# Splitting the up block ahead of the down product's additions, and a last down product that goes from PSUM into the residual

## The edit

- In the FFN, both engines split "up" of the next pair before VectorE adds the down product; block gate 1 is split before the first activation.
- facc of the pairs before the last goes into the residual while the last up product runs; the last down product goes from PSUM into the residual, and TensorE's wait for a free bank is on that.
- At the launch the modulation blocks, the filter's spectrum, the split of win 0 and the sums of the second half of the filter stand in another order.
- In the attention three modulation blocks stand before the scores and between them.
- The last norm (before the experts) writes only the full values ht, no high and low parts.

```diff
@@ tensor, launch @@
             filter_taps(1)
+            even_modulation(2)
+            even_modulation(3)
             pe.wait_ge(c_filt, 32)
             filter_spectrum(0, (0, 1))
-            even_modulation(2)
-            filter_spectrum(0, (2,))
+            even_modulation(4)
             pe.wait_ge(c_even, 32)
             norm_mean(0, ssum0, xsq[:, KT - 1], T, 7, 104)
-            even_modulation(3)
+            filter_spectrum(0, (2,))
+            even_modulation(5)
+            norm_wide(0, T, 3)
             filter_spectrum(0, (3, 4))
-            norm_wide(0, T, 3)
-            for i in (4, 5, 6):
-                even_modulation(i)
+            even_modulation(6)
             pe.wait_ge(setup, 2)
             filter_l1(0)
-            filter_l1(1)
             even_modulation(7)
             even_columns(0)
...
+            filter_l1(1)
             filter_spectrum(1, range(5))
@@ tensor, ffn_down @@
-                    pe.wait_ge(ff_added, 8 * pair + (d + 2 if d >= 3 else 4))
+                    if pair == FF_PAIRS - 1 and d >= 3:
+                        pe.wait_ge(res_done, KT + d - 2)
+                    else:
+                        pe.wait_ge(ff_added, 8 * pair + (d + 2 if d >= 3 else 4))
@@ tensor, attention @@
+            modulation("oda", 2 * UNIT, 7)
+            modulation("oda", 2 * UNIT + 1, 7)
             scores(0)
+            modulation("oda", 2 * UNIT + 2, 7)
             scores(1)
-            for i in range(2 * UNIT, 3 * UNIT):
-                modulation("oda", i, 7)
+            for i in range(3, UNIT):
+                modulation("oda", 2 * UNIT + i, 7)
@@ scalar, launch @@
             filter_abs(0)
-            for n in range(3):
-                filter_copy(n)
+            filter_copy(0)
+            filter_copy(1)
             act.wait_ge(setup, 2)
             norm_root(0, T, 7, 104)
-            filter_copy(3)
-            filter_copy(4)
-            filter_abs(1)
+            for n in range(2, 5):
+                filter_copy(n)
+            through("win", 0)
             even_rows(0)
-            norm_scale(0, sq0, T, 0, emod, 0, also=lambda d: through("win", 0) if d == 0 else None)
+            norm_scale(0, sq0, 0, emod, 0, also=lambda d: filter_abs(1) if d == KT - 1 else None)
@@ scalar, FFN @@
+            through("gate", 1)
             act.wait_ge(used, ORDER["gate", 0] + 1)
             silu(0)
             split_a(0)
-            through("gate", 1)
             for r in range(FF_PAIRS - 1):
-                through("down", r)
+                through("up", r + 1)
                 act.wait_ge(used, ORDER["gate", r + 1] + 1)
                 silu(r * 2 + 2)
-                through("up", r + 1)
-                through(*(("gate", r + 2) if r + 2 < FF_PAIRS else ("down", r + 1)))
+                through(*(("gate", r + 2) if r + 2 < FF_PAIRS else ("oin", 0)))

                 split_a(r * 2 + 2)
             through("oin", 1)
@@ scalar, last norm @@
             norm_root(3, L, 4, 0)
-            norm_scale(3, sq, L, O_MOE, omod, 24, full=ht)
@@ vector, launch @@
             norm_reciprocal(0, T)
+            through("win", 0)
             even_mod(0)
...
-            norm_dve(0, xin, sq0, 3, T, emod, 0, also=lambda d: through("win", 0) if d == 1 else None)
+            norm_dve(0, xin, sq0, 3, emod, 0)
@@ vector, FFN @@
+            def residual_down(d, src):
+
+                for h in range(2):
+                    at = slice(h * L, (h + 1) * L)
+                    m = vv.scalar_tensor_tensor(out=res[:, d, at], in0=src[:, at], scalar=emod[:, 40 + d, h:h + 1],
+                                                in1=res[:, d, at], op0=ALU.mult, op1=ALU.add)
+                return m
+
             odd_mod(0, 7)
+            through("gate", 1)
             activate(0, ORDER["up", 0] + 1)
-            through("gate", 1)
             for r in range(FF_PAIRS - 1):
-                through("down", r)
+                through("up", r + 1)
                 add_down(r, ORDER["down", r] + 1)
-                through("up", r + 1)
-                through(*(("gate", r + 2) if r + 2 < FF_PAIRS else ("down", r + 1)))
+                if r == FF_PAIRS - 2:
+                    dve.wait_ge(ff_added, 8 * (FF_PAIRS - 1) + 4)
+                    for d in range(KT):
+                        m = residual_down(d, facc[:, d])
+                    own.step(m)
+                through(*(("gate", r + 2) if r + 2 < FF_PAIRS else ("oin", 0)))
                 activate(r + 1, ORDER["up", r + 1] + 1)

-            def residual_down(d):
-
-                dve.wait_ge(ff_added, 8 * (FF_PAIRS - 1) + 4 + d + 1)
-                for s in range(2):
...
-                m.then_inc(res_done, 1)
-                if d in (2, KT - 1):
-                    through("oin", 0 if d == 2 else 1)
-
+            through("oin", 1)
             dve.wait_ge(oa_read, 1)
             gains(omod, 0, "o_norm1", 2)
-            add_down(FF_PAIRS - 1, ORDER["down", FF_PAIRS - 1] + 1, also=residual_down)
+            for d in range(KT):
+                dve.wait_ge(*((ff_d, 7 * (FF_PAIRS - 1) + d + 1) if d < KT - 1 else
+                              (used, ORDER["down", FF_PAIRS - 1] + 1)))
+                residual_down(d, ps[4 + d % 3][:]).then_inc(res_done, 1)
@@ vector, last norm @@
+            def norm_last(n, bank):
+                dve.wait_ge(n_wide, n + 1)
+                for d in range(KT + 1):
+                    if d < KT:
+                        vv.scalar_tensor_tensor(out=ht[:, d], in0=res[:, d, 0:L], scalar=gain[:, n, d, 0:1],
+                                                in1=ps[bank][:, 0:L], op0=ALU.mult, op1=ALU.mult).then_inc(ht_scaled, 1)
+                    if d:
+                        dve.wait_ge(ht_scaled, d)
+                        vv.tensor_scalar(ht[:, d - 1], ht[:, d - 1], omod[:, 23 + d, 0:1], None,
+                                         ALU.add).then_inc(n_h, 1)
...
-            norm_dve(3, res, sq, 5, L, omod, 24, full=ht)
+            norm_last(3, 5)
```

More of the change, by code:

```diff
@@ L339, in build @@
         n_ready = sem("n_ready")
+        ht_scaled = sem("ht_scaled")
         w_ps = sem("w_ps")
@@ L1113, in norm_root, with norm_scale @@
                                      bias=eps[:]).then_inc(n_root, 1)
-            def norm_scale(n, sqb, width, h_free, mod, shift, full=None, also=None):
+            def norm_scale(n, sqb, h_free, mod, shift, also=None):
                 act.wait_ge(used, h_free) if h_free else None
@@ L1118, in norm_scale @@
                     act.wait_ge(n_h, 8 * n + d + 1)
[L1119 to L1125, removed]
+                    for s in range(2):
+                        at = slice(s * L, (s + 1) * L)
+                        m = nc.scalar.activation(hhi[:, d, at], sqb[:, d % 2, at], ACT.Identity,
+                                                 bias=mod[:, shift + d, s:s + 1])
                     m.then_inc(n_hi, 1)
@@ L1207, in _ @@
             norm_root(1, T, 5, 0)
-            norm_scale(1, sq, T, ORDER["gate", 0], emod, 24)
+            norm_scale(1, sq, ORDER["gate", 0], emod, 24)
             odd_rows(0)
@@ L1235, in _ @@
             norm_root(2, T, 4, 0)
-            norm_scale(2, sq, T, ORDER["down", FF_PAIRS - 1] + 1, omod, 0)
+            norm_scale(2, sq, ORDER["down", FF_PAIRS - 1] + 1, omod, 0)
             odd_rows(1)
@@ L1464, in norm_reciprocal, with norm_dve @@
                 vv.reciprocal(rinv[:, 0:width // P], root[:, 0:width // P]).then_inc(n_inv, 1)
-            def norm_dve(n, src, sqb, bank, width, mod, shift, full=None, also=None):
+            def norm_dve(n, src, sqb, bank, mod, shift):
                 dve.wait_ge(n_wide, n + 1)
-                halves = [slice(s * L, (s + 1) * L) for s in range(width // L)]
+                halves = [slice(s * L, (s + 1) * L) for s in range(2)]
                 def lo(d):
                     dve.wait_ge(n_hi, 8 * n + d + 1)
[L1473 to L1480, removed]
+                    for s, at in enumerate(halves):
+                        m = vv.scalar_tensor_tensor(out=hlo[:, d, at], in0=sqb[:, d % 2, at],
+                                                    scalar=mod[:, shift + d, s:s + 1],
+                                                    in1=hhi[:, d, at].bitcast(F32), op0=ALU.add, op1=ALU.subtract)
                     m.then_inc(n_ready, 1)
                 for d in range(KT):
-                    h = sqb[:, d % 2, 0:width] if full is None else full[:, d, :]
                     if d >= 2:
@@ L1487, in norm_dve @@
                     for s, at in enumerate(halves):
[L1488 to L1492, removed]
+                        m = vv.scalar_tensor_tensor(out=sqb[:, d % 2, at], in0=src[:, d, at],
+                                                    scalar=gain[:, n, d, s:s + 1], in1=ps[bank][:, at],
+                                                    op0=ALU.mult, op1=ALU.mult)
                     m.then_inc(n_h, 1)
@@ L1495, in norm_dve @@
                         lo(d - 1)
```

(28 more changed lines are left out.)

## The computation

```python
def even_layer(x, ctx, mod_x, mod_c, ...):
    def run(s, mod):
        sh1, sc1, g1, sh2, sc2, g2 = mod
        p = modulate(s, norm1, sh1, sc1) @ w_in
        y_h = hyena_mix(p[..., :3 * HY_WIDTH], ...)
        y_f = fourier_mix(p[..., 3 * HY_WIDTH:])
        s = s + g1 * (jnp.concatenate([y_h, y_f], axis=-1) @ w_out)
        return s + g2 * swiglu(modulate(s, norm2, sh2, sc2), ffn_wg, ffn_wu, ffn_wd)
```

## The kernel as it stood

| what | us |
|---|---|
| median of 3 runs (range) | 1977.76 (1977.72 to 1978.04) |
| the profiled execution: time, span | 1980.77, 1978.9 |
| TensorE busy in the span | 1860.8 (94%) |
| VectorE busy in the span | 1335.1 (67%) |
| ScalarE busy in the span | 1001.9 (51%) |
| first matmul of the block win 0 begins at | 57.94 |
| TensorE busy in 400 to 500 | 91.06 |
| addition of the last down product to facc, one tile | 0.68 to 0.69 |
| its tile into the residual (L1646, two halves) | 0.88, or 1.92 beside GpSimd's sum |
| first matmul of the oin blocks begins at | 760.26 |
| last norm on VectorE (L1488 to L1474) | 920.71 to 930.69 |
| first matmul of the experts begins at | 953.42 |

### Profiler output for the unedited kernel

How to read it: one execution, slowest core, us unless ns; L and a number is a source line. 1 busy time by engine, 2 the same in 40 slices (tenths; PEclk the granted TensorE clock), 3 DMA queues, 4 the chain that set the end, 5 groups by cost and what they waited for, 6 DMA issues and landing times.

```text
span 1978.9 us, 23035 instructions
## 1 busy us (share of the span) xinstructions
PE 1860.8 (94%) x8862; PEld 1491.1 (75%) x8862; DVE 1335.1 (67%) x1207; ACT 1001.9 (51%) x895; POOL 75.2 (4%) x71
## 2 busy tenths in 40 slices
PE   7899898989989978888999999999999999999997
PEld 3677786777777756757788888888888888888886
DVE  3544934343343365855888888888888888888887
ACT  2422423211211223353667777776777776776764
POOL 3000320000000010002000000000000000000000
PEclk9899998999999997988899999999999999999999
DMA  8443345122212216341699998999989889999894
GB/s 331 175 181 149 123 175 211 66 74 97 85 64 106 85 64 264 132 192 49 251 351 342 354 365 330 345 344 360 352 328 367 343 336 355 339 356 348 344 357 153
DMA packets 68566, 477.07 MB, mean 241 GB/s; under 512 B 7531, under 2 KB 9036, under 8 KB 11548
## 3 DMA queue, kind: packets, MB, share of 16 engines
q1 hardware_dynamic: 66176, 469.79, 62.9%
q0 software_dynamic: 1264, 4.20, 0.6%
q10 hardware_dynamic: 1068, 2.29, 0.4%
HBM read 475.20 MB, written 1.05 MB: 241 GB/s over the span
## 4 chain that ended last, share of the span: by engine, by line
PE 89%; DVE 6%; issue 1%; DMA 1%; ACT 1%; POOL 0%; ACTq 0%; SPq 0%; DVEq 0%
PE ps L510 11%; PE ps L964 11%; PE ps L966 10%; PE ps L965 10%; PE ps L512 10%; PE ps L511 10%; PE ps L994 5%; PE ps L995 5%; PE ps L996 5%; DVE wlo L1397 2%; PE ps L932 2%; PE ps L528 1%; PE ps L982 1%; DMA raw<-w_oda 1%; PE ps L567 1%
## 5 line engine op out<-in xcount | busy, mean ns | idle before, releaser
L1397 DVE TENSOR_TENSOR wlo<-raw,whi 128x2048 fp32r<-128x2048 f32 x397 | 903.0, 2289 | 166.1 <-ACT whi L1045 165.2
L1045 ACT ACTIVATE whi<-raw 128x2048 fp32r<-128x2048 f32 x397 | 755.0, 1917 | 224.4 <-PE ps L966 98.9
L964 PE MATMUL ps<-whi,ghi 128*128 128x512 f32 x896 | 359.2, 401 | 1.7 <-DVE glo L1855 1.6
L966 PE MATMUL ps<-whi,glo 128*128 128x512 f32 x896 | 354.1, 395 | 0.0
L965 PE MATMUL ps<-wlo,ghi 128*128 128x512 f32 x896 | 353.9, 395 | 0.0
L510 PE MATMUL ps<-hhi,whi 128*128 128x512 f32 (+1 forms) x784 | 299.7, 382 | 45.1 <-DVE wlo L1397 45.0
L511 PE MATMUL ps<-hlo,whi 128*128 128x512 f32 (+1 forms) x784 | 294.6, 376 | 0.0
L512 PE MATMUL ps<-hhi,wlo 128*128 128x512 f32 (+1 forms) x784 | 294.4, 375 | 0.0
L510 PEld LDWEIGHTS ps<-hhi,whi 128*128 128x128 f32 x784 | 154.4, 197 | 84.8 <-DVE wlo L1397 49.6
L966 PEld LDWEIGHTS ps<-whi,glo 128*128 128x128 f32 x896 | 169.2, 189 | 39.6
L964 PEld LDWEIGHTS ps<-whi,ghi 128*128 128x128 f32 x896 | 169.3, 189 | 38.2 <-issue 1.8
(11 more groups left out here) (283 smaller groups left out, 1756.0 us busy)
## 6 DMA issues: line engine op xcount, KB each, us to landing
raw<-w_moe SPq DMA_DIRECT2D x337, 1024.0 KB, 5.7
raw<-w_ffn SPq DMA_DIRECT2D x33, 1024.0 KB, 5.5
raw<-w_ada SPq DMA_DIRECT2D x24, 1024.0 KB, 6.2
raw<-w_oda SPq DMA_DIRECT2D x24, 1024.0 KB, 5.3
raw<-w_in SPq DMA_DIRECT2D x10, 1024.0 KB, 7.0
raw<-w_oin SPq DMA_DIRECT2D x9, 1024.0 KB, 11.2
raw<-w_out SPq DMA_DIRECT2D x4, 1024.0 KB, 4.8
raw<-w_oout SPq DMA_DIRECT2D x4, 1024.0 KB, 7.0
```

The source lines that it names most:

```text
L964: mm(ps[bank][:], ghi[:, k], w[0], start=(k == 0), stop=False)
L966: m = mm(ps[bank][:], glo[:, k], w[0], start=False, stop=(k == KT - 1))
L1045: return nc.scalar.activation(dst, src, ACT.Copy, scale=scale)
L1397: vv.tensor_tensor(wlo[:, at % SPLIT], raw[:, slot], whi[:, at % SPLIT].bitcast(F32), ALU.subtract).then_inc(raw_free[slot], 1)
```

## Measured

Change in run time: -3.4%.

The kernel after takes 1910.78 us (median of 4 runs, 1908.84 to 1911.3) against 1977.9 us (4 runs, 1977.72 to 1978.18) in the same comparison: 67.1 us less, a ratio of 0.966 with a 95% interval of 0.9648 to 0.9672.

What follows compares the result with a forecast made beforehand. The prediction took TensorE to bound the FFN, with "up" split only after the down product's last addition. Its terms, 50 + 7 + 12 + 4 + 3 + 3 = 79 us off 1977.8, gave 1899 us, range 1888 to 1918.

Steps and rivals of the forecast that it cites:

- The up gap, 10 x 5.0 us: FFN, before each up product: splitting "up" during the gate product takes 5.0 us from each of ten pairs, 50 us.
- New waits elsewhere: FFN, gate product: VectorE has room, as activation, two splits and their waits need about 9 of 10.9 us.
- The way to the other side: FFN: each pair waits before its down product by more than the 5 us won, about 1985 us; slower: chance 0.02.
- Gate 1, 7 us: FFN, before gate 1: 6.5 us of TensorE idling go with the split ahead of the first activation, 7 with slower matmuls.
- The end of the FFN, 12 us: FFN's end: one-step addition from PSUM, earlier "oin" 1 split, shorter w_oda wait, last activation about 1 us later; 12 us.
- The attention, 4 us: Attention: the 8.10 us wait for w_oda shrinks by 4 us.
- The launch, 3 us less: Launch: TensorE no longer waits for GpSimd's filter sums ahead of the first block; part comes back behind it; 3 us.
- The last norm, 3 us: Last norm, before the experts: doing it without its split gives 3 us.

## Review

### Why the prediction was right in its direction and range, and 12 us too good

Forecast were 79 us off, 1899 us with a range of 1888 to 1918; measured were 67.1 us off, 1910.8 us. **The main cause is the one forecast: TensorE no longer waits for the split of the up block behind VectorE's additions. With the splits of the up block moved ahead and nothing else changed, the kernel took 1929.49 us against 1979.45 us, 50.0 us less.** Point by point:

- *The up gap, 10 x 5.0 us.* Right, in place and size. In the traces of the kernels before and after, nine pairs differ by 43.7 us (2.9 us ahead at the addition of down 0, 46.6 us at that of down 9), 4.85 us each. The forecast took the cost as 3.0 us of idle time and 2 us of slow matmuls behind it. With the split left late and each gap only filled with 11 unused matmuls the kernel took 1960.34 us against 1979.45, 19.1 us less: that is the clock's part, shown by itself. The Trainium skill, "TensorE: Matmul & The Clock Gate", Part 1, lists an idle state of 1.2 GHz and a busy one of 2.4 GHz and calls the slow one the default that activity releases. The spacings of 0.43 and 0.23 us behind and far from the gap, and the filled gap without a 0.43 in it, agree.
- *New waits elsewhere.* The forecast said that VectorE has room for the split during the gate product. TensorE is busy 100.00 us of the window from 400 to 500, so it has. The way to the other side that was named (down products that wait) didn't happen.
- *Gate 1, 7 us.* Place right, size wrong: 4.4 us (1.5 us behind at the first matmul of gate 0, 2.9 ahead at the first addition). The wait shrank from 6.26 to 2.48 us and didn't go, and about eight matmuls behind it still run slowly. The forecast read only where the split stands relative to the activation. In front of it VectorE's program has odd_mod(0, 7), which waits for a product that TensorE does at the end of the gate and up products. The chain of waits of the kernel after shows it:

```profile
334.20 0.81 PE ps L541 x8
...
335.03 0.04 DVE omod L1452
...
335.14 2.29 DVE wlo L1400
```

  The split could only begin at 335.14, when TensorE had nothing else to do.
- *The end of the FFN, 12 us.* Right: from the first matmul of down 10 to the oin blocks 38.5 us became 26.6, 11.9 less. The forecast's terms were a cheaper addition, an earlier split of the oin blocks and a later activation. The last activation is late by 0.65 us (TensorE's wait before down 10 went from 2.82 to 3.47 us), where 1 was forecast. With the tail changed alone the kernel took 1964.05 us against 1979.45, 15.4 us less; with only the order of the tail's splits changed, 3.4 us less. So most of it is the cheaper residual; the wait for w_oda, which the forecast named beside it, was the smaller part. Of the 11.94 us with which that load stands in the chain of waits, TensorE itself had sat idle for only 3.35.
- *The attention, 4 us.* 2.9 us in the two traces (from 65.9 to 68.8 ahead), but no run changes the attention alone, and that is less than this piece varies with its code unchanged: from its first product to the transposes behind the last load it takes 22.5 us in the kernel before, 20.0 to 24.0 in the five runs that leave its code as it was, and 19.6 in the kernel after. So the term is neither shown nor refuted. The step was that the wait for the w_oda loads shrinks. The sum of TensorE's waits for them hardly did: 2.29 and 1.20 us before, 0.49 and 2.92 after. What went is the wait between the two groups of scores, which a modulation block now fills. The kernel before:

```profile
841.20 3.67 PE L861 MATMUL ps<-kpad,qt 128*128 128x512 f32 x8 [3.18 <-DVE sc L1733]
```

  and the kernel after:

```profile
775.28 3.67 PE L866 MATMUL ps<-kpad,qt 128*128 128x512 f32 x8 [0.30 <-DVE sc L1744]
```

  The last load ends this piece in both. Before, it follows TensorE's use of two modulation blocks behind the scores, 6.1 us behind the end of VectorE's last split there (840.7), and lands in 8.10 us. After, three such blocks are used before the second group of scores, and the load begins 0.9 us behind the same split, right behind two others, and takes 10.43 us; it lands 2.9 us earlier, counted from the split. From the chain of waits of the kernel after:

```profile
775.67 10.43 DMA raw<-w_oda
```

- *The launch, 3 us less.* Wrong, and in its sign. The step was "TensorE no longer waits for GpSimd's filter sums; part comes back behind that block". All came back, and more. Ahead of the first product TensorE had waited only 0.90 us for those sums; most of what was won there came from the other wait, for the split of win 0, which was 6.47 us, and in its place stand 3.35 us of waiting for the norm. Behind that product TensorE now waits 3.50 us for the sums. The second product begins 2.3 us later in the kernel after, of which 0.6 us is the first table's later landing; with the launch changed alone it begins 1.7 us later, and the time was 1978.1 us against 1977.32 (ratio 0.9996 to 1.0015). The sums now start behind the norm's last tile, and the third of them takes 2.92 us where it took 0.99.
- *The last norm, 3 us.* Wrong: nothing. VectorE did get faster, from 1.24 to 0.65 us a tile, but TensorE needs 1.17 us a tile there for the router's products and the transposes, as it did before: from the first of them to the last it takes 8.4 us in both. It was the bound, hidden behind a VectorE of nearly the same pace. TensorE's timeline before:

```profile
924.59 0.86 PE L908 MATMUL ps<-rw,ht 128*128 128x8 f32 x4
925.30 0.67 PE L913 MATMUL ps<-ident,ht 128*128 128x128 f32 x2
925.76 0.86 PE L908 MATMUL ps<-rw,ht 128*128 128x8 f32 x4
```

  and after, with VectorE's next work:

```profile
855.18 0.86 PE L916 MATMUL ps<-rw,ht 128*128 128x8 f32 x4
855.89 0.67 PE L921 MATMUL ps<-ident,ht 128*128 128x128 f32 x2
856.35 0.86 PE L916 MATMUL ps<-rw,ht 128*128 128x8 f32 x4
...
860.84 0.24 DVE L1801 TENSOR_TENSOR lg<-ps,vec 128x8 f32<-128x8 f32 x2 [4.43 <-PE ps L916]
```

  VectorE has done its last tile at 855.3; behind two memsets it then sits idle for 4.43 us, until TensorE is through.

Between these places the trace of the kernel after gains another 5.1 us that nobody forecast (1.9 from oin 0 to oin 2, 1.4 until the scores, 1.8 behind the attention's loads). Some 3 of them don't come from the change: with only the launch changed, and so with the code of before in these places, the first two pieces took 20.3 and 50.8 us, against 22.2 and 51.9 in the trace of the kernel before and 20.3 and 50.5 in that of the kernel after. That is also why the medians differ by 3 us less than the spans: the profiled execution of before was 2.9 us over its median. The last 1.8 us, from 65.3 to 63.5, stay open; in the five runs that leave this code as it was the piece took 64.3 to 66.1 us.

Missed against the forecast were 4.7 us at the launch, 3 in the last norm, 2.6 at gate 1, 1.1 in the attention and 2.2 in the pairs, 13.6 us; 79 less these, plus the 2.1 us left of what came unasked, is 67.5, against 67.1 measured. That this adds up so well is partly luck, as single pieces of unchanged code differ by 1 to 2 us, and the one of the attention by 4. The misses all lie on one side; the range held because the term of 50 us, most of the sum, was right in its mechanism and its size.

### What to carry to other kernels

When the same wait stands in every turn of a loop, look in the program order of the engine that ends it for work that nobody waits for; moving a split across eight additions gave 50 us here, more than all else. Count such a gap twice, as idle time and as slow matmuls behind it, and read the second from the spacing of the matmuls. Before you price a faster step on one engine, measure the pace of its consumer in the same rows, and before you price an earlier step, read every wait that stands ahead of it in its engine's program: the two terms that brought nothing or less than nothing (norm, launch) and the one that came out too small (gate 1) failed at just that. And before you book 1 or 2 us of one trace to a change, look at the same piece in a run that leaves it alone.

### What the runs showed of the hardware

- VectorE's step into the residual took twice as long beside GpSimd's sums when both its tiles came from SBUF, and no longer when the large one came from PSUM. Two halves of a tile took 0.88 us alone and 1.89 to 1.92 us beside a whole sum of GpSimd with facc as the source; with a bank of PSUM as the source they took 0.88 us, GpSimd busy or not, and GpSimd's sum took 1.30 us instead of 1.50. The timelines of GpSimd at the tail, before:

```profile
736.43 1.50 POOL L1931 TENSOR_TENSOR ssum<-ssum,sq 128x512 f32<-128x512 f32 x1 [1.02 <-ACT sq L1108]
```

  and after:

```profile
680.19 1.30 POOL L1942 TENSOR_TENSOR ssum<-ssum,sq 128x512 f32<-128x512 f32 x1 [0.80 <-ACT sq L1116]
```

- In other places it was GpSimd that lost, while VectorE's split of a block, which also reads two tiles from SBUF, kept its time or nearly so. At the tail of the kernel before the split took 2.28 us and the sum beside it 2.59 instead of 1.50 (rows of both engines):

```profile
729.05 2.28 DVE L1397 TENSOR_TENSOR wlo<-raw,whi 128x2048 fp32r<-128x2048 f32 x1
729.87 2.59 POOL L1931 TENSOR_TENSOR ssum<-ssum,sq 128x512 f32<-128x512 f32 x1 [1.03 <-ACT sq L1108]
```

  At the launch the third sum of the filter's second half took 0.99 us in the kernel before, with VectorE idle. In the kernel after, and in the same way with the launch changed alone, it took 2.92 us beside a split of 2.48:

```profile
67.31 2.48 DVE L1400 TENSOR_TENSOR wlo<-raw,whi 128x2048 fp32r<-128x2048 f32 x1 [2.39 <-ACT whi L1053]
67.73 2.92 POOL L1948 TENSOR_TENSOR hf<-hf,hb 128x384 f32<-128x384 f32 x1
```

  The Trainium skill, "GPSIMD Engine Reference", section 1 (Specifications), lists GpSimd's way into SBUF as shared with VectorE, in contention with VectorE's instructions that have two SBUF inputs. The 1.92 against 0.88 us, the 2.59 against 1.50 and the 2.92 against 0.99 agree with it.
- When the first matmul starts varies by more than a microsecond, from 7.62 to 8.77 us over the seven traces, by when the small tables have landed. That is as large as what the launch's order is worth, so such a change is judged by the distance between two instructions of the trace and not by the span.
